# Planning the set-up and the first norm of a hybrid decoder layer: input rows first, gate scalars by halves of the tiles

**Profiler page.** One profiled execution on the slowest core, in us unless ns is written; L12 is line 12 of the kernel. 1 busy time (PEld: TensorE's weight loads), 2 busy tenths in 40 slices (PEclk: granted clock), 3 DMA queues, 4 the chain that ended last, 5 costly groups with the idle time before them and its releaser, 6 DMA issues.

```text
span 3013.3 us, 57080 instructions; the slowest of 8 cores (2984.3 to 3013.3 us)
## 1 busy us (share of the span) xinstructions
PE 2694.1 (89%) x18700; PEld 1836.0 (61%) x18700; DVE 1547.5 (51%) x3450; ACT 885.9 (29%) x2288; POOL 228.1 (8%) x217
## 2 busy tenths in 40 slices
PE   3769999999998978988789599799999999999995
PEld 2557888888887757766666454445444454444442
DVE  3666777777776547768554322532333323333236
ACT  4734465554554433444321101100000000000003
POOL 2000000000000000000021100011100111001100
PEclk9789999999999979999767779799999999999997
DMA  9253254244333435454455952477545774467723
GB/s 234 81 85 62 55 85 67 61 75 67 77 59 61 62 34 55 50 63 56 123 151 168 213 129 77 75 84 81 62 41 70 85 84 57 43 70 84 84 30 126
DMA packets 517416, 250.42 MB, mean 83 GB/s; under 512 B 364649, under 2 KB 488453, under 8 KB 513418
## 3 DMA queue, kind: packets, MB, share of 16 engines
q0 software_dynamic: 307152, 105.00, 31.9%
q1 hardware_dynamic: 209982, 141.78, 19.1%
HBM read 302.02 MB, written 49.71 MB: 117 GB/s over the span
## 4 chain that ended last, share of the span: by engine, by line
PE 79%; DMA 7%; DVE 6%; issue 3%; ACT 2%; SPq 1%; DVEq 0%; POOL 0%; ACTq 0%; POOLq 0%
PE pb L1228 12%; PE pb L1641 11%; PE pb L1645 11%; PE pb L1653 11%; PE pb L1188 9%; PE pb L1618 4%; PE pb L1262 4%; PE pb L1182 2%; DMA sst_s<-hn 1%; SPq L2883 1%; DMA xs<-xin 1%; PE pb L1371 1%; PE pb L1378 1%; PE pb L1433 1%; PE pb L1366 1%
## 5 line engine op out<-in xcount | busy, mean ns | idle before, releaser
L1228 PE MATMUL pb<-hT,w 128*128 128x348 bf16 (+1 forms) x2976 | 498.8, 315 | 14.6 <-DVE K L2159 6.8
L2156 DVE TENSOR_TENSOR fft<-sil,pb 128x512 bf16<-128x512 f32 x132 | 73.2, 554 | 609.6 <-PE pb L1645 609.6
L1228 PEld LDWEIGHTS pb<-hT,w 128*128 128x128 bf16 x2976 | 292.2, 99 | 150.1 <-issue 16.5
L1641 PE MATMUL pb<-h2t,wg 128*128 128x512 bf16 (+1 forms) x2112 | 364.7, 326 | 1.3 <-DVE h2t L2156 1.3
L1645 PE MATMUL pb<-h2t,wu 128*128 128x512 bf16 (+1 forms) x2112 | 364.7, 326 | 0.0
L1653 PE MATMUL pb<-wd,fft 128*128 128x512 bf16 x1584 | 343.6, 379 | 7.1 <-DVE fft L2156 7.1
L2135 ACT ACTIVATE sil<-pb 128x512 f32<-128x512 f32 x132 | 64.8, 491 | 935.2 <-PE pb L1641 935.2
L2156 DVE TENSOR_TENSOR x<-x,pb 128x512 f32<-128x512 f32 x396 | 271.9, 688 | 84.1 <-PE pb L1653 81.4
L1641 PEld LDWEIGHTS pb<-h2t,wg 128*128 128x128 bf16 x2112 | 179.3, 98 | 170.1 <-issue 1.6
L1645 PEld LDWEIGHTS pb<-h2t,wu 128*128 128x128 bf16 x2112 | 178.9, 98 | 166.1
L1653 PEld LDWEIGHTS pb<-wd,fft 128*128 128x128 bf16 x1584 | 154.2, 98 | 193.0 <-issue 8.7
(11 more groups left out here) (372 smaller groups left out, 3870.3 us busy)
## 6 DMA issues: line engine op xcount, KB each, us to landing
w<-w_in POOLq DMA_DIRECT2D x52, 512.0 KB, 7.9
wd<-w_down POOLq DMA_DIRECT2D x11, 2048.0 KB, 19.8
wg<-w_gate POOLq DMA_DIRECT2D x44, 512.0 KB, 7.9
wu<-w_up POOLq DMA_DIRECT2D x44, 512.0 KB, 10.5
xs<-xin SPq DMA_DIRECT2D x17, 1024.0 KB, 7.2
xs<-xin SPq DMA_DIRECT2D x36, 256.0 KB, 2.5
y<-wd SPq DMA_DIRECT2D x9, 1024.0 KB, 3.9
gbc<-GRd SPq DMA_DIRECT2D x32, 256.0 KB, 3.6
```

Of the source, the lines that this page charges most:

```text
L1228: ins = pe.matmul(b[:, 0:n + 4], W3[:, kc, :], hT3[:, kc, t0:t0 + n + 4], start=(kc == 0), stop=(kc == 15))
L1641: ins = pe.matmul(b[:, 0:n], wg[:, kc, :], H2T3[:, kc, t0:t0 + n], start=(kc == 0), stop=(kc == 15))
L2156: done(dve.tensor_tensor(out, a, b, op), *what)
```

**Old kernel.**

- time, median of 3 runs: 3025.53 us
- lowest of these: 3021.26 us
- profiled execution, its time: 3015.07 us
- its span (slowest core; the others 2984.3 to 3005.5): 3013.3 us
- PE busy in the span: 2694.1 us (89%)
- DVE, ACT, POOL busy: 1547.5, 885.9, 228.1 us
- HBM read, written: 302.02, 49.71 MB

**Computes.**

```python
def hybrid_layer(x, gdn_conv, gdn_S, ssm_conv, ssm_h, p):
    h = rmsnorm(x, p['attn_norm_w'])
    proj = h @ p['w_in'].astype(jnp.float32)
    qkv_raw, z_g, b_raw, a_raw, z_s, xbc_raw, dt_raw = jnp.split(proj, offs, axis=-1)
    qkv, gdn_conv_new = causal_conv(qkv_raw, gdn_conv, p['gdn_conv_w'], None)
    q, k, v = jnp.split(qkv, [GDN_QK, 2 * GDN_QK], axis=-1)
    ...
    beta = jax.nn.sigmoid(b_raw)
    g = -jnp.exp(p['gdn_A_log']) * jax.nn.softplus(a_raw + p['gdn_dt_bias'])
    o, gdn_S_new = gated_delta_chunked(q, k, v, g, beta, gdn_S)
    ...
    dt = jax.nn.softplus(dt_raw + p['ssm_dt_bias'])
    y, ssm_h_new = ssd_chunked(xs, dt, -jnp.exp(p['ssm_A_log']), Bh, Ch, ssm_h)
    ...
    x = x + mix @ p['w_out']
    h2 = rmsnorm(x, p['ffn_norm_w'])
    ff = jax.nn.silu(h2 @ p['w_gate']) * (h2 @ p['w_up'])
    return x + ff @ p['w_down'], states
```

**Change tried.** Set-up steps become nodes of the plan. Rows of `xin` have a node of their own on a pseudo-engine `dma` (5.3 us each). The zeros are stored behind tile 13, the 32 scalar columns of `w_in` loaded behind tile 5, the third dense weight block later on POOL, the norm's weight row on ACT's queue. The squares go into `xnb` in place of an own buffer. The scalars are computed in two parts: tiles 0 to 7 (`a` = 0) and tiles 8 to 16 (`a` = 1), with buffers for 9 tiles used twice. Buffers are laid out anew, so that staging of the norm lies away from those that the first half of unit 0 uses (`ktm`, `ntm`, `pbm` keep their places; one `xs` and the norm's weight row move into the convolution buffers of unit 1). In the scheduler a change of ACT's table no longer sets a node back by 1.3 us in the choice but by 30 in rank, for the whole kernel.

```diff
-TIE, FLOOR = 0.1, 300.0
+TIE, FLOOR, TURN = 0.1, 300.0, 30
...
+                turn = 0.0
+                soon = int(t * 10.0)
                 if tab and tab != table:
                     t += 1.3
-                key = (int(t * 10.0), first[k], t)
+                    turn = TURN
+                key = (soon, first[k] + turn, t)
...
             else:
-                w = [(S, ('grow',), 3.0)]
+                w = [(S, ('grow', 0), 3.0), (P, ('nwt',))]
+            if u == 0 and a:
+                w.append((S, ('grow', 1), 3.0))
             p.add(S, ('gbc', u, tg), 0.1, r, w)
...
 def plan_start(p):
+    r = -1000.0
+    p.add(S, ('rows',), 1.5, r)
+    p.add(S, ('small',), 3.0, r, [(S, ('rows',))])
+    p.add(P, ('cwt',), 4.5, r, [(S, ('rows',), 6.0)], 'R', (A, ('cw',)))
...
+    p.add(L, ('wab',), 2.4, r, [(S, ('norm', 5))])
+    p.add(S, ('zeros',), 0.3, r, [(S, ('norm', 13))])
     for t in range(17):
         r = -1000.0 + t
-        w = [(S, ('norm', t - 3), 6.0)] if t >= 3 else []
+
+        w = [('dma', ('x', t - 1))] if t else []
+        if t >= 3:
+            w.append((S, ('norm', t - 3), 1.5))
+        p.add('dma', ('x', t), 5.3, r, w)
+        w = [('dma', ('x', t))]
...
-    p.add(P, ('ab0',), 7.0, r, t16, 'R', (V, ('ab',)))
-    p.add(P, ('ab1',), 0.5, r, [(P, ('ab0',))])
-    p.add(V, ('ab',), 1.2, r, [(P, ('ab1',))])
-    p.add(A, ('sc1',), 2.5, r, [(V, ('ab',))], table='exp')
...
+    for a in (0, 1):
+        last = 16 if a else 7
+        w = [(A, ('nT', last, 0)), (V, ('nT', last, 1)), (L, ('wab',), 5.0)]
+        if a:
+            w += [(V, ('ga', 0)), (A, ('sc1', 0))]
+        p.add(P, ('ab', a), 4.0, r, w, 'R', (V, ('ab', a)))
+        p.add(V, ('ab', a), 0.9, r, [(P, ('ab', a))])
...
+    XNB = [Region(MX_AT + 8192 * i + 4096, 4096).take("xnb%d" % i, 2048, BF16) for i in range(2)]
+    XS = [Region(at, 8192).take("xs%d" % i, 2048) for i, at in enumerate((MX_AT + 20480, MX_AT + 28672, CV_AT + 20480))]
+    ANWB = Region(CV_AT + 28672, 8192).take("anwb", 2048)
...
         def setup():
+            act.dma_start(ANWB, attn_norm_w.broadcast_to([128, D])).then_inc(C.inc('anwb', 'anwb', by=16), 16)
+
+        def na():
             act.wait_ge(*C.at('small_in'))
             done(act.activation(NA, NA, AF.Exp), 'na_exp')
...
+        def cw():
             act.wait_ge(*C.at('ps', 'cw'))
...
-            done(act.activation(SQJ, XS[t % 3], AF.Square, accum_out=SSX[:, t:t + 1]), 'ss', t)
+            done(act.activation(XNB[t % 2], XS[t % 3], AF.Square, accum_out=SSX[:, t:t + 1]), 'ss', t)
```

More of the change, by code:

```diff
@@ L110, in lists @@
         at = {}
-        out = {e: [] for e in ('pe', 'act', 'dve', 'pool', 'sp')}
+        out = {e: [] for e in ('pe', 'act', 'dve', 'pool', 'sp', 'dma')}
         def begin(k):
@@ L219, in plan_dense @@
                     last = -(-(t0 + n_) // 128) - 1
-                    w += [(A, ('nT', last, 0)), (V, ('nT', last, 1))]
+                    w += [(A, ('nT', last, 0)), (V, ('nT', last, 1)), (A, ('nw',))]
+                if u == 1 and q == 0 and c == 0:
+                    w += [(V, ('norm', 16))] if j < 2 else [(V, ('sums',)), (P, ('rows', 1))]
                 if c == nc_ - 1 and q == 0 and n >= 3:
@@ L235, in plan_dense @@
         r = period(u - 1, 1 if un[0] == 'g' and j == 2 else 0) + 61 + j
-        p.add(S, ('hst', n), 0.1, r, [(P, ('fs', *FMO[n - 2]))] if n >= 2 else [])
+        p.add(S, ('hst', n), 0.1, r, [(P, ('fs', *FMO[n - 2]))] if n >= 2 else [(S, ('norm', 12))])
         w = [(P, ('fm', u, j, nc_ - 1, 3)), (S, ('hst', n), 3.0)]
@@ L249, in plan_dense @@
         p.add(V, ('fs', u, j), 1.1, r, [(A, ('fs', u, j))])
-        p.add(P, ('ft', u, j), 0.15, r, [(A, ('fs', u, j)), (A, ('tap', u, j, nc_ - 1, 0))], 'D', (A, ('ft', u, j)))
+        p.add(P, ('ft', u, j), 0.15, r, [(A, ('fs', u, j)), (A, ('tap', u, j, nc_ - 1, 0))] + ([(P, ('sums',))] if n == 1 else []), 'D', (A, ('ft', u, j)))
         w = [(P, ('ft', u, j))]
@@ L275, in plan_dense @@
                     if u == 0:
-                        w.append((V, ('sums',)))
+                        w.append((V, ('norm', 16)))
                     if u >= 9:
@@ L324, in plan_gdn @@
         p.add(A, ('lnk', u, a), 0.6, r, w, table='exp')
-        p.add(V, ('lnk', u, a), 0.6, r, [(A, ('lnk', u, a))] + ([(V, ('sums',))] if u == 0 else []))
+        p.add(V, ('lnk', u, a), 0.6, r, [(A, ('lnk', u, a))] + ([(V, ('sums',) if a else ('neg',))] if u == 0 else []))
         p.add(A, ('kd', u, a), 0.25, r, [(V, ('lnk', u, a))], table='exp')
@@ L356, in plan_gdn @@
             w += [(S, ('pbl', u - 1, tg), 3.5) for tg in (2 * a, 2 * a + 1)]
+        else:
+            w.append((S, ('zeros',), 6.0))
         p.add(S, ('rpo', u, a), 0.2, r, w)
@@ L365, in plan_gdn @@
                 w.append((P, ('x', u - 1, 4 * tg + 3)))
+            elif a:
+                w.append((V, ('norm', 16)))
             p.add(S, ('pbl', u, tg), 0.1, r, w)
@@ L378, in plan_gdn @@
                 w = [(V, ('nt', u, tg)), (P, ('qt', u, tg)), (A, ('egb', u, tg))]
-                if u:
-                    w.append((P, ('o', u - 1, 4 * tg + 3)))
+                w.append((P, ('o', u - 1, 4 * tg + 3)) if u else (V, ('norm', 16)))
                 p.add(P, ('qk', u, tg), 0.9, r + 4, w, 'R', (V, ('qk', u, tg)))
@@ L427, in plan_gdn @@
                 w.append((S, ('gst', u - 1), 2.0))
+            if u == 0 and t % 8 == 0:
+                w.append((A, ('tot', t // 8)))
             p.add(V, ('up', u, t), 0.36 if t != 7 else 0.75, r, w)
@@ L570, in plan_start @@
 def plan_start(p):
+    r = -1000.0
+    p.add(S, ('rows',), 1.5, r)
+    p.add(S, ('small',), 3.0, r, [(S, ('rows',))])
+    p.add(P, ('cwt',), 4.5, r, [(S, ('rows',), 6.0)], 'R', (A, ('cw',)))
+    p.add(A, ('cw',), 0.4, r, [(P, ('cwt',))])
+    p.add(P, ('nwt',), 0.3, r, [(P, ('cwt',))], 'R', (A, ('nw',)))
+    p.add(A, ('nw',), 0.4, r, [(P, ('nwt',))])
+    p.add(A, ('na',), 0.8, r, [(S, ('small',), 4.0)], table='exp')
+    p.add(V, ('na',), 0.2, r, [(A, ('na',))])
+    p.add(L, ('wab',), 2.4, r, [(S, ('norm', 5))])
@@ L571, in plan_start @@
+    p.add(S, ('zeros',), 0.3, r, [(S, ('norm', 13))])
     for t in range(17):
         r = -1000.0 + t
-        w = [(S, ('norm', t - 3), 6.0)] if t >= 3 else []
+        w = [('dma', ('x', t - 1))] if t else []
[3 more added lines that the diff above has]
+        w = [('dma', ('x', t))]
         if t:
             w.append((A, ('norm', t - 1)))
-        p.add(A, ('norm', t), 2.9, r, w, table='exp')
-        p.add(V, ('norm', t), 2.4, r, [(A, ('norm', t))] + ([(P, ('nT', t - 2, 1))] if t >= 2 else []))
+        if t >= 2:
+            w.append((P, ('nT', t - 2, 1)))
+        p.add(A, ('norm', t), 2.7, r, w, table='exp')
+        p.add(V, ('norm', t), 2.4, r, [(A, ('norm', t))])
@@ L578, in plan_start @@
         p.add(S, ('norm', t), 0.1, r, [(V, ('norm', t))])
         for kq in (0, 1):
-            p.add(P, ('nT', t, kq), 0.5, r, [(V, ('norm', t))] + [(P, ('nT', t - 1 + kq, 1 - kq))][0 if t + kq else 1:], 'R', ((A, V)[kq], ('nT', t, kq)))
+            w = [(V, ('norm', t))]
+            if t + kq:
+                w.append((P, ('nT', t - 1 + kq, 1 - kq)))
+            p.add(P, ('nT', t, kq), 0.5, r, w, 'R', ((A, V)[kq], ('nT', t, kq)))
             w = [(P, ('nT', t, kq))] + ([((A, V)[kq], ('nT', t - 1, kq))] if t else [])
-            p.add((A, V)[kq], ('nT', t, kq), 1.1, r, w)
+            p.add((A, V)[kq], ('nT', t, kq), (1.0, 0.7)[kq], r, w)
@@ L593, in plan_start @@
[L593 to L600, removed]
@@ L601, in plan_start @@
-    p.add(A, ('rows',), 0.6, r, [(P, ('rows',))])
-    p.add(A, ('xwc',), 0.5, r, [(V, ('sums',))], table='exp')
-    p.add(S, ('grow',), 0.4, r, [(A, ('rows',)), (A, ('xwc',))])
+    for a in (0, 1):
[5 more added lines that the diff above has]
+        p.add(V, ('ab', a), 0.9, r, [(P, ('ab', a))])
+        p.add(A, ('sc1', a), 2.2, r, [(V, ('ab', a))] + ([(V, ('neg',)), (V, ('rest', 0))] if a else []), table='exp')
+        w = [(A, ('sc1', a)), (V, ('na',))]
+        if a:
+            w += [(P, ('cum', 0)), (P, ('rest', 0)), (P, ('tot', 0))]
+        p.add(V, ('ga', a), 1.3 if a else 0.4, r, w)
+        w = [(V, ('ga', a))]
+        p.add(P, ('cum', a), 0.5, r, w + ([(P, ('rows', 0))] if a else []), 'R', (V, ('cum', a)))
+        p.add(P, ('rest', a), 0.5, r, w + ([(A, ('xwc', 0))] if a else []), 'R', (V, ('rest', a)))
+        p.add(P, ('tot', a), 0.5, r, w, 'R', (A, ('tot', a)))
+        p.add(A, ('eg0', a), 0.4, r, [(P, ('cum', a))], table='exp')
+        p.add(A, ('tot', a), 0.4, r, [(P, ('tot', a))], table='exp')
+        p.add(V, ('cum', a), 0.8, r, [(P, ('cum', a)), (A, ('eg0', a))] + ([(P, ('rows', 0))] if a else []))
+        p.add(V, ('rest', a), 0.5, r, [(P, ('rest', a)), (A, ('sc1', a))] + ([(A, ('xwc', 0))] if a else []))
+        if a == 0:
+            p.add(V, ('neg',), 0.5, r, [(V, ('cum', 0)), (A, ('eg0', 0))])
+        else:
```

(190 more changed lines are left out.)

160 lines of the change are left out of this document (74 added, 86 removed).

**After the run.** The edit cost 1.1% of the run time.

The changed kernel takes 3049.3 and 3056.1 us, the kernel before 3009.5 to 3025.5 us in four runs: the ratio is 1.0109, with a 95% interval from 1.0055 to 1.0162. It is 1.1% slower.

What follows compares the result with a forecast made beforehand. In the first 200 us no engine is full; transfers bind until the last tile is normed, then unit 0's serial inverse. Savings of 10 + 16 + 8 = 34 us, reordering at zero, led to 2990 us, range 2962 to 3017 us.

Steps and rivals of the forecast that it cites:

- the new rule for table turns reorders ACT in the whole kernel: Whole kernel: the changed scheduler rule reorders ACT, but ACT ends only 2% of the chain; counted as zero.
- The norm was to end 10 us earlier: Norm at the start: storing the zeros (2.1 MB at 209 GB/s) behind most rows brings its end some 10 us forward.
- The chain of unit 0 was to save 16 us: Unit 0, 140 to 200 us: the first half's inverse runs under the norm, saving 16 of PE's 23.5 us idle.
- 8 more from products moved under the norm: Norm: unit 0's products move to where PE waits for rows, adding 8 us to the saving.
- the 34 us forecast for the head: First 200 us: the total saving, 10 + 16 + 8 = 34 us.
- The other side: Units 1 to 3: reordered lists delay dense blocks whose buffers wait for the norm; head's gain lost, about 3035 us.

**Why the prediction was wrong.**

The forecast was 2990 us, about 1% faster; measured was 3049.3 and 3056.1 us against 3009.5 to 3025.5 before, 1.1% slower.

**Main cause.** The change alters what the list scheduler plans from and how it chooses, so the order of every engine's list changes for the whole kernel, and the new order behind unit 0 costs 43 to 49 us. With the changed set-up, buffers and scalars kept and only the old order put back behind unit 0, the kernel took 3003.2 us instead of 3052.7 (mean of its two runs): 49 us less by these times, 43 us when each is measured against the kernel before that ran beside it. In the trace of that run units 1 to 7 take 18 us less, units 8 to 13 take 6 us less, and the sample phase (from the last prompt SSM state stored to the output projection) 24 us less. In two places the traces show what costs the time, and both are transfers that meet or fail to overlap:

- In units 3 to 6 two weight loads of 512 KB, in unit 7 one, are issued within 2.5 us of a 64 KB load that the triangular inverse waits for. That load lands after 5.4 to 8.6 us instead of a median of 2.7, and PE waits up to 4.5 us a unit (core 0). Holding ten weight loads back until it had landed, with the order unchanged, cut units 3 to 7 from 587.8 to 570.5 us (576.0 before); the whole kernel took 3037.2 us. The plan counts 3.5 us for this load whatever else moves, so the collision costs nothing in it. The Trainium skill, "DMA: Bandwidth & Descriptors", section "Queues, rings and completion order", says that each transfer engine takes turns between the queues it has work for, a packet at a time; the trace agrees in so far as the small load on one queue takes two to three times as long beside weight loads on another.
- In the sample phase the SSM states start 69 us behind the DeltaNet states instead of 32 (core 0) and are left over at the end: the last SSM state is stored 94 us behind the last DeltaNet state instead of 75, and PE waits 41.6 us for such loads instead of 31.2. With the old order put back in this phase alone, it took 228.5 us instead of 252.5. Ranking the SSM nodes earlier, one number, cut the wait to 3.3 us, the phase to 208.0 and the kernel to 3007 us, which is more than the loss.

What costs 8 us in units 1 and 2 and 8 us in units 8 to 13 is not known.

**The step that failed** is "the new rule for table turns reorders ACT in the whole kernel, but ACT ends only 2% of the chain; I put that at zero". The term that was put at nothing is the largest of all, 43 to 49 us the other way. ACT's share says what ACT's work costs in the old order. It doesn't say what a new order of PE, SP and POOL costs, and the lists of all engines come out of the same choice. Nor is the rule alone to blame: in the kernel before, the rule by itself gave 3064 us, and the changed kernel with the old rule 3071 us (one run each). Both of these lose 11 us in units 1 to 7 and 24 to 27 us in the sample phase, which has the same long tail of SSM states. In units 1 to 7 the cause there seems to be another in the main, since the small load lands after a median of 2.8 and 2.9 us (core 0). Why each change of the plan's input ends in a worse list stays open.

**The norm was to end 10 us earlier** once the two stores of zeros stood behind the rows. That was wrong in sign: its last transposes begin at 119.2 us, before at 103.9 (means over the cores). Zeros and small loads did leave its way, and the first square begins at 12.0 us instead of 25.5 (slowest cores). But ACT no longer waits for rows. Before, its squares waited 16.7 us for them; the same group, in the stretch from 25 us to the end of the norm, core 0 of the kernel before:

```profile
L1690 ACT ACTIVATE sqj<-xs 128x2048 bf16<-128x2048 f32 x17 | 32.5, 1911 | 16.7 <-DMA xs<-xin 16.7
```

and of the changed kernel, with the copies of the transposed tiles:

```profile
L1755 ACT ACTIVATE xnb<-xs 128x2048 bf16<-128x2048 f32 x16 | 30.6, 1909 | 0.7 <-PE pb L1266 0.7
L1764 ACT COPY hT<-pb 128x1024 bf16<-128x1024 bf16 x16 | 16.1, 1006 | 11.2 <-PE pb L1266 11.2
```

Now the copies wait 11.2 us for PE's transposes, and PE, working its list in order, has 164 dense products (28.6 us) between them after 44 us, where the kernel before had 48 (11.2 us) from 25 us to the end of its norm. That these make the norm slower is read from the trace; no run tried it alone. The rule is not what lengthens it in the main: alone in the kernel before it leaves the last transposes at 102.7 us, and the changed kernel with the old rule has them at 114.3.

**The chain of unit 0 was to save 16 us, and 8 more from products moved under the norm.** That was right in kind and too large in size: of the 34 us forecast for the head in all, unit 0 ends 17 us earlier, although the norm ends later. PE's idle time from 140 to 200 us falls from 23.5 to 15.2 us, by 8 and not by 16. On core 0 the first products of the inverse start at 166.6 us instead of 191.1. Having the scalars of tiles 0 to 7 in mid-norm does not bring that by itself: with the old rule the changed kernel ends unit 0 at 284.1 us and the rule alone at 283.6, where both together give 269.5 and the kernel before 286.6. So the rule was no zero at the head either. With the old order behind unit 0 the kernel runs at 0.9966 of the kernel before, some 10 us of 3010: of the 17 us, that much reaches the end.

**The other side, "the reordered lists delay the dense blocks of units 1 to 3; about 3035 us"**, had the right kind of cause and only a small part of the place. Units 1 and 2 did take 8 us longer, but PE's waits from 120 to 420 us (core 0) name none of the norm's buffers; units 3 to 7 (12 us), units 8 to 13 (8 us) and the sample phase (25 us) paid the rest.

**What to carry to other kernels.**

Where one list scheduler orders the whole program, a change at its start is a change everywhere: freeze the order behind the part you work on, or give the reordering a term of its own in the sum; here it was the largest. Give the planner a cost for transfers that meet: here the small load on the critical path needed the queues to itself for about 3 us, and weight loads with slack could wait for it. Where two streams of transfers share a stretch, look at how long the second runs alone at the end, not at which of them starts first.

**What the runs showed of the hardware.**

A 64 KB load that lands after a median of 2.7 us in the kernel before took up to 8.6 us beside two loads of 512 KB, and 3.2 us at most once these were issued behind it (core 0, 400 to 900 us). A gain of 17 us at 270 us of a 3 ms program reached its end as a gain of some 10 us (0.9966 of the time before), with the order behind it that of the kernel before. In the traces of the two it shrinks step by step: 15 us are left behind unit 7, 13 behind unit 13, 12 at the output projection, 11 at the end.
